# Rotary partner of keys and queries: copied across partitions by ScalarE instead of permuted by a TensorE matmul

## What was changed

The 60 permutation matmuls are left out, with the list that delayed them. ScalarE copies each quarter of a tile (32 partitions) from PSUM to the partitions of its partner in `ropet`, as f32: four copies for a tile of 128 rows, two for one of 64. VectorE multiplies that copy by the sines in place. ScalarE now waits for VectorE to have finished the tile two before, and the tiles rotate over eight banks instead of six. The queries of the other branch (`qp`) keep their permutation matmul.

```diff
-            def rope(r, bank2, np_, n, t):
-                claim(bank2)
-                pw.wait_ge(ACT.sem, ACT.at("rope_in", r))
-                qa = t[:, r % 2, 512:768].bitcast(BF16)[0:np_, 0:n]
-                pe.matmul(ps[0:np_, bank2, 0:n], lhsT=cmat[0:np_, 0:np_], rhs=qa, start=True,
-                          stop=True).then_inc(MM.sem, MM.up("rope_turned", r))
-                emptied[bank2] = (DVE, ("rope_sin", r))
...
+            every = list(range(8))
+
             def roped(r, wname, w0, rows, c0, n, src):
...
-                b = bank_of["rope", r] = turn_of(tiles)
+                b = bank_of["rope", r] = turn_of(every)
...
                 emptied[b] = (DVE, ("rope_cos", r))
-                rope_later(r, 6 + r % 2, rows, n, ropet)
...
             def rope_in(r, b, np_, n, t):
+
                 aw.wait_ge(MM.sem, MM.at("rope_full", r))
                 if r > 1:
-                    aw.wait_ge(MM.sem, MM.at("rope_turned", r - 2))
-                act.activation(out=t[:, r % 2, 512:768].bitcast(BF16)[0:np_, 0:n], in_=ps[0:np_, b, 0:n],
-                               func=AF.Copy).then_inc(ACT.sem, ACT.up("rope_in", r))
+                    aw.wait_ge(DVE.sem, DVE.at("rope", r - 2))
+                for p in range(0, np_, 32):
+                    a = act.activation(out=t[p ^ 32:(p ^ 32) + 32, r % 2, 768:768 + n], in_=ps[p:p + 32, b, 0:n], func=AF.Copy)
+                a.then_inc(ACT.sem, ACT.up("rope_in", r))
...
-            def rope(r, b, b2, np_, n, cos_ap, sin_ap, t, out):
+            def rope(r, b, np_, n, cos_ap, sin_ap, t, out):
                 t_, u_ = t[0:np_, r % 2, 0:n], t[0:np_, r % 2, 768:768 + n]
                 if r > 1:
                     after("rope", r - 2)
                 vw.wait_ge(ACT.sem, ACT.at("rope_in", r))
                 tt(t_, ps[0:np_, b, 0:n], cos_ap, ALU.mult, "rope_cos", r)
-                vw.wait_ge(MM.sem, MM.at("rope_turned", r))
-                tt(u_, ps[0:np_, b2, 0:n], sin_ap, ALU.mult, "rope_sin", r)
+                tt(u_, u_, sin_ap, ALU.mult, "rope_sin", r)
                 after("rope_sin", r)
```

More of the change, by code:

```diff
@@ L486, in _ @@
                     roped(R_DQ + h * 3 + g, ("dq", h // 2), h % 2 * 128, 128, c0, n, lambda kc, c0, n: hA[:, kc, c0:c0 + n])
-            rope_rest()
-            every = list(range(8))
             for g, (c0, n) in enumerate(QA):
@@ L1269, in _ @@
             for g, (c0, n) in enumerate(KG):
-                rope(R_KPE + g, bank_of["rope", R_KPE + g], 6 + (R_KPE + g) % 2, 64, n, *key_tables(g, c0, n, 64), ropet,
+                rope(R_KPE + g, bank_of["rope", R_KPE + g], 64, n, *key_tables(g, c0, n, 64), ropet,
                      kpe[0:64, c0:c0 + n])
@@ L1274, in _ @@
                     r = R_DK + h * 4 + g
-                    rope(r, bank_of["rope", r], 6 + r % 2, 128, n, *key_tables(g, c0, n, 128), ropet, dk[:, h, c0:c0 + n])
+                    rope(r, bank_of["rope", r], 128, n, *key_tables(g, c0, n, 128), ropet, dk[:, h, c0:c0 + n])
             vw.wait_ge(MM.sem, MM.at("rope_full", R_DK + 31))
@@ L1279, in _ @@
                     r = R_DQ + h * 3 + g
-                    rope(r, bank_of["rope", r], 6 + r % 2, 128, n, cos_lo[:, c0:c0 + n], sin_lo[:, c0:c0 + n], ropet,
+                    rope(r, bank_of["rope", r], 128, n, cos_lo[:, c0:c0 + n], sin_lo[:, c0:c0 + n], ropet,
                          (dqm[0:64, h, 0, c0:c0 + n], dqm[64:128, h, 1, c0:c0 + n]))
```

## What the kernel has to compute

```python
def apply_rope(x, cos, sin):
    x1, x2 = jnp.split(x, 2, axis=-1)
    return jnp.concatenate([x1 * cos - x2 * sin, x2 * cos + x1 * sin], axis=-1)

z = h @ w_in
c_q, c_kv, k_pe, dq, dk, dv, gate_logits = jnp.split(z, _in_split_points(), axis=-1)
k_pe = apply_rope(k_pe[:, :, None, :], cos_m, sin_m)[:, :, 0]
dq = apply_rope(dq.reshape(b, s, DIFF_HEADS * 2, DIFF_HEAD_DIM), cos_d, sin_d)   # 16 heads of 64
dk = apply_rope(dk.reshape(b, s, DIFF_HEADS * 2, DIFF_HEAD_DIM), cos_d, sin_d)
```

## Baseline

| what | value |
|---|---|
| time, median of 3 runs | 2590.66 us |
| profiled execution: time / span of its slowest core | 2590.2 us / 2588.7 us |
| spans of the 8 cores | 2584.0 to 2588.7 us |
| TensorE (PE) busy, whole span | 2437.6 us (94%) |
| VectorE (DVE) busy, whole span | 1217.3 us (47%) |
| ScalarE (ACT) busy, whole span | 897.5 us (35%) |
| chain that ended last | PE 90%, DVE 4%, DMA 3%, ACT 2%, issue 1% |
| tiles of keys, 257 to 395 us: PE / DVE / ACT busy | 138.00 / 72.30 / 24.10 us of 138 |
| tiles of queries, 395 to 450 us: PE / DVE / ACT busy | 54.69 / 45.32 / 10.40 us of 55 |
| granted TensorE clock from 257 to 450 us | 1.00 |

### One profiled run, no edit

The page is one execution under the profiler, slowest core; times in us unless marked ns, Lnnn a source line. Parts: engine busy times, 40 slices in busy tenths (PEclk is TensorE's granted clock), DMA queues, the critical chain, the costliest instruction groups (busy, mean ns, idle before and its releaser), DMA issues.

```text
span 2588.7 us, 45571 instructions; the slowest of 8 cores (2584.0 to 2588.7 us)
## 1 busy us (share of the span) xinstructions
PE 2437.6 (94%) x18160; PEld 1597.8 (62%) x18160; DVE 1217.3 (47%) x2138; ACT 897.5 (35%) x1285; POOL 134.4 (5%) x223
## 2 busy tenths in 40 slices
PE   3889999899999999999999999999999999999995
PEld 1334446577766667766666666666666666666664
DVE  3545558333344333335333335565366446636644
ACT  2332111477677777512111236421022012102232
POOL 0000002000000000000000000000000000000011
PEclk8889999999999999999999999999999999999998
DMA  9220313000002000237564843244344434454435
GB/s 216 81 86 3 65 33 66 15 5 8 9 9 33 6 8 2 45 68 125 86 119 94 167 74 50 50 77 89 64 74 79 85 66 75 89 89 74 74 68 131
DMA packets 38654, 171.93 MB, mean 66 GB/s; under 512 B 3760, under 2 KB 11312, under 8 KB 29872
## 3 DMA queue, kind: packets, MB, share of 16 engines
q0 software_dynamic: 28656, 131.94, 30.1%
q1 hardware_dynamic: 9792, 37.08, 4.9%
HBM read 292.53 MB, written 8.40 MB: 116 GB/s over the span
## 4 chain that ended last, share of the span: by engine, by line
PE 90%; DVE 4%; DMA 3%; ACT 2%; issue 1%; DVEq 0%; ACTq 0%; SPq 0%
PE ps L788 24%; PE ps L800 12%; PE ps L666 9%; PE ps L608 7%; PE ps L471 7%; PE ps L583 4%; PE ps L685 4%; PE ps L673 4%; PE ps L437 4%; DMA xst<-xkv 3%; PE ps L589 2%; PE ps L591 2%; PE ps L697 1%; PE ps L408 1%; PE ps L728 1%
## 5 line engine op out<-in xcount | busy, mean ns | idle before, releaser
L788 PE MATMUL ps<-h,wslg 128*128 128x342 bf16 (+1 forms) x4224 | 615.8, 308 | 0.0
L788 PEld LDWEIGHTS ps<-h,wslg 128*128 128x128 bf16 x4224 | 409.8, 97 | 205.0
L964 ACT ACTIVATE pT<-ps 128x768 bf16<-128x768 f32 (+1 forms) x576 | 414.5, 740 | 154.2 <-PE ps L583 80.8
L1086 ACT ACTIVATE cbuf<-ubuf,cst 128x1025 f32<-128x1025 f32 x88 | 109.4, 1243 | 550.4 <-DVE ubuf L1118 550.4
L800 PE MATMUL ps<-aT,wslg 128*128 128x342 bf16 (+3 forms) x1848 | 270.0, 308 | 0.0
L800 PEld LDWEIGHTS ps<-aT,wslg 128*128 128x128 bf16 x1848 | 179.1, 97 | 89.8
L666 PE MATMUL ps<-hA,wslg 128*128 128x342 bf16 (+1 forms) x1440 | 224.2, 308 | 0.0
L608 PE MATMUL ps<-dv,pT 128*128 128x129 bf16 (+1 forms) x2304 | 193.4, 220 | 17.3 <-DVE dd L1343 17.3
L608 PEld LDWEIGHTS ps<-dv,pT 128*128 128x128 bf16 (+1 forms) x2304 | 160.2, 105 | 56.6 <-issue 25.7
L583 PE MATMUL ps<-dqm,dk 128*128 128x384 bf16 (+1 forms) x768 | 174.8, 309 | 12.5 <-ACT pT L964 6.1
L666 PEld LDWEIGHTS ps<-hA,wslg 128*128 128x128 bf16 x1440 | 139.6, 97 | 69.4
(11 more groups left out here) (241 smaller groups left out, 2703.4 us busy)
## 6 DMA issues: line engine op xcount, KB each, us to landing
wslg<-wflat POOLq DMA_DIRECT2D x103, 512.0 KB, 5.6
wslg<-wflat POOLq DMA_DIRECT2D x23, 1024.0 KB, 13.3
wslg<-wflat POOLq DMA_DIRECT2D x28, 704.0 KB, 7.2
xst<-xkv SPq DMA_DIRECT2D x16, 1024.0 KB, 10.2
wsl<-wflat POOLq DMA_DIRECT2D x11, 1024.0 KB, 10.1
xa<-xq SPq DMA_DIRECT2D x2, 2050.0 KB, 18.4
xb<-xq SPq DMA_DIRECT2D x2, 2050.0 KB, 16.3
wxkv<-wflat POOLq DMA_DIRECT2D x4, 1024.0 KB, 21.4
```

Of the source, the lines that this page charges most:

```text
L788: m = pe.matmul(ps[:, b, 0:n], lhsT=wv[:, kc, :], rhs=h3[:, kc, c0:c0 + n], start=kc == 0, stop=kc == KC - 1)
L964: act.activation(out=pT[:, u % 4, :, 0:n], in_=ps[:, u % 2 * 2:u % 2 * 2 + 2, 0:n], func=AF.Exp, scale=float(64.0 ** -0.5 if kind == "d" e ...
```

## Timing with the edit

Change in run time: -0.63%.

| | before | after |
|---|---|---|
| time, median of all runs taken with the result | 2596.16 us (6 runs) | 2576.66 us (6 runs) |
| ratio of the times, 95% interval | | 0.9937 [0.9913, 0.9961] |
| profiled execution: time / span of the slowest core | 2590.2 / 2588.7 us | 2576.88 / 2575.3 us |
| first key projection to first latent projection, each of the 8 cores | 193.3 us | 180.5 us |
| first latent projection to last up-projection, 8 cores | 2024.9 to 2026.5 us | 2022.5 to 2029.2 us |

A forecast was written before the change was run, and what follows sets the result against it. TensorE was taken to bound the key and query stage; removing 36 x 0.22 + 24 x 0.145 = 11.4 us from 2590.66 gave 2579.3 us. Forecast 2579.5 us, 8 times in 10 between 2576 and 2588 us.

The forecast's parts named there:

- The price of a matmul: Key and query projections on TensorE: each permutation matmul costs the gap between tiles, 0.22 us wide, 0.145 us narrow.
- the sum: Removed permutation matmuls on TensorE's chain: 36 x 0.22 + 24 x 0.145 = 11.4 us gained.
- ScalarE's copies are hidden: ScalarE in the key and query stage: four copies, about 2.4 us wide, 1.8 narrow, below TensorE's 3.45 and 2.33 us.
- VectorE keeps up: VectorE on query tiles: four operations of about 0.51 us, with gaps some 2.2 us, under TensorE's 2.33 us.
- The way to a slower kernel: ScalarE and VectorE alternate: 4.5 us wide, 4.0 narrow, 67 us more, 2657 us; slower by over 2% had chance 0.03.
- What follows only starts earlier: After the key and query stage: later work only starts earlier, so 2590.66 - 11.4 = 2579.3 us.
- Two more banks: PSUM banks for the stage's tiles: eight instead of six take up jitter; no size given.

## Afterwards

### Why the prediction was right

The main cause of the outcome is TensorE's own time for the 60 permutation matmuls. TensorE was the engine without pause in the stage of the keys and queries, and the stage became 12.8 us shorter on all eight cores, 193.3 to 180.5 us. With 60 such matmuls put back into the changed kernel, unread and waiting for nothing, the stage took 192.5 us again and the kernel was as slow as before (ratio 1.0006, interval 0.9994 to 1.0018). That kernel had six PSUM banks for the tiles and the changed one has eight; against the changed kernel with six banks, run on the same chip, the 60 matmuls alone differ, and they cost 11.4 us of the stage (192.5 to 181.0 us) and 12.1 us of the time (2596.8 to 2584.7 us).

- *The price of a matmul.* The prediction took the gaps between the projections of successive tiles, 0.22 us wide and 0.145 us narrow, and 11.4 us in all. The run with the matmuls put back shows 0.22 us for a wide one, with no other engine involved. This held.
- *What was left out of the sum.* 12.8 us were gained, not 11.4. The sum took all matmuls of 512 columns as equal and gave the end of the stage no price of its own. First, the four k_pe matmuls have 64 rows. The chain of the kernel before shows 0.33 us for them, and 3.57 us instead of 3.45 for the 16 projections behind each (start us, us, what; L385 are the permutation matmuls, L471 the projections; the last line is the permutation matmul of the first `dk` tile):

```profile
264.28 0.33 PE ps L385
264.61 3.57 PE ps L471 x16
...
275.98 0.33 PE ps L385
276.31 3.57 PE ps L471 x16
279.87 0.22 PE ps L385
```

  That is 0.45 us each and not 0.22; four times 0.23 are 0.9 us, less about 0.1 us that the change from 64 to 128 columns behind k_pe still costs in the changed kernel. Second, at the end of the stage TensorE had no next tile to put between the last tile and its permutation, so it waited for ScalarE's copy (start us, us, instruction, idle before; L496 is the first latent projection):

```profile
447.05 2.49 PE L471 MATMUL ps<-hA,wsl 128*128 128x341 bf16 x16
449.38 0.31 PE L385 MATMUL ps<-ropet,cmat 128*128 128x342 bf16 x1
450.24 0.30 PE L385 MATMUL ps<-ropet,cmat 128*128 128x341 bf16 x1 [0.55 <-ACT ropet L832]
450.47 1.79 PE L496 MATMUL ps<-hA,wsl 128*128 128x384 bf16 x10
```

  From the last tile's first projection to the first latent projection 3.42 us pass; a narrow tile and two matmuls of 0.145 us would be 2.62 us, so the handover cost 0.8 us. With these the sum is 11.4 + 0.8 + 0.8 = 13.0 us, for 12.8 measured. Both terms could have been read ahead.
- *ScalarE's copies are hidden.* Predicted: as long for 32 partitions as for 128, 2.4 us a wide tile and 1.8 us a narrow one. Measured: 587 ns a wide copy, 1.83 us for the four of a narrow tile, against the 2.33 us that TensorE gives it. With one copy instead of four the stage took the same 180.5 us, so the extra copies cost the stage nothing.
- *VectorE keeps up.* Predicted 2.2 us of 2.33 for a query tile; measured 2.09 us with the gaps between its operations. It works without its wait of 0.26 us for TensorE and has a wait of 0.24 us for ScalarE in its place, in a period shorter by 0.145 us.
- *The way to a slower kernel.* The prediction gave 67 us more if ScalarE and VectorE took turns instead of overlapping. Forced to do so by a single half of the scratch tile, the kernel took 2656.99 us, 63.8 us more than the lowest run of the kernel before beside it. The mechanism is real; that the price came out so near is partly luck. The tiles came every 4.67 and 4.12 us, not 4.5 and 4.0, which by the same sum would be 75 us; less reached the end, because TensorE runs ahead of the two engines and works on the latents while they finish the last tiles. In the changed kernel the second half of the scratch tile keeps this away.
- *What follows only starts earlier.* From the first latent projection to the last up-projection the cores took 2024.9 to 2026.5 us before and 2022.5 to 2029.2 us after. No later stage took the gain back.
- *Two more banks.* With six banks instead of eight the stage was 181.0 us, 0.6 us longer, all at the first latent tile. The prediction counted on the banks for jitter inside the stage; there they bring nothing. A further 2 us, by which the whole time with six banks was longer on the same chip than with eight banks and one copy, lie outside the stage and are not explained.

The traces account for 12.8 us, a ratio of 0.9951. The measured 0.9937 rests on four runs of the kernel before, one of which took 2601.67 us; without it the ratio is 0.9948, 13.4 us, which leaves 0.6 us for anything else, less than the runs differ by. The forecast of 2579.5 us lies 2.8 us above the measured median of 2576.66 us; half of that is the two terms left out of the sum.

### What to carry to other kernels

Where one engine runs without pause, price an instruction taken from it by the gap that it leaves between its neighbours' starts, and look at the first and last tiles of the stage separately: odd shapes and the handover at the end cost more here than the regular tile. Work moved to another engine was free here because its time and its successor's each fitted into the period and overlapped. Before such a move, check that they do, and count the buffers between them: with one half of the scratch tile instead of two the same change lost 64 us against the kernel before. Splitting a copy by partitions did not split its time (587 ns for 32 partitions, 597 ns for 128), so count copies by their columns.

### What the runs showed of the hardware

A copy of 32 partitions that shifts them to another group of 32 took as long as an unshifted one of 128: 587 against 597 ns for 512 columns. Four copies in a row, each from and to another group of 32 partitions, did not overlap at all; in the chain of the run with one half of the scratch tile they start 0.60 us apart:

```profile
306.55 0.59 ACT ropet L812
307.15 0.59 ACT ropet L812
307.75 0.60 ACT ropet L812
```

The Trainium skill's page "ScalarE: Activation LUTs", section "What ACT_TABLE_LOAD costs", gives 186 ns and 0.833 ns a column for an activation with immediate scale and bias, an estimate of 612 ns for 512 columns; the trace is near it at 587 ns. The page also says that back-to-back instructions overlap by about 93 ns; these copies did not. Other instructions of the changed kernel did: four squares of 512 columns from PSUM, 0.58 to 0.61 us each, start 0.48 us apart and take 2.04 us together, where the four copies take 2.39 us:

```profile
150.85 2.04 ACT L843 ACTIVATE ckv_sq<-ps 128x512 bf16<-128x512 f32 x4
```

The two differ in function, partitions, shift and output type; which of these prevents the overlap was not tried.

A matmul of 64 rows and 64 columns between matmuls of 128 rows and 64 columns cost 0.33 us, and the 16 behind it 0.12 us more, where one of 128 rows cost 0.21 to 0.22 us and nothing behind it, at the same granted clock of 1.00 (2.4 GHz). The Trainium skill's page "TensorEngine Tiling (Array Packing)", section "Key Properties", says that changing the tiling mode drains TensorE; these rows fit that and give a price for this case, 0.23 us for the change there and back. That the time is a drain, they do not show.
